# Two transformer blocks on one core: sums cleared elsewhere, expert results accumulated in memory, loads waited for one by one

### Which function is being tuned?

```python
# first block, each of 2 layers (xl latent, xc context)
h = rmsnorm(x, norm1_g) * (1 + scale1) + shift1
mix = concat([mla(h @ w_in), window_attention(...), short_conv(...)])   # latent attention: 6 heads, q and k of 96
x = x + g1 * (mix @ w_o)
h2 = rmsnorm(x, norm2_g) * (1 + scale2) + shift2
aff = softmax(h2 @ router_w); top_aff, idx = top_k(aff.T, 2 * n_tok // 16)   # each of 16 experts picks tokens
y = (silu(xg @ w_gate) * (xg @ w_up)) @ w_down * top_aff
x = x + g2 * zeros.at[idx].add(y)                                        # the sums F
# second block, one layer
ya = rms_norm((softmax(q1 k1) - lam * softmax(q2 k2)) @ v, g_sub) * (1 - lam_init)   # differential, 4 heads
yb = gated_scans(...); yn = neighborhood_attention(q, k, v, rpb)         # bias by relative position, 4 heads
x = x + mod2 * (concat([ya, yb, yn]) @ w_out)
h2 = rms_norm(x, norm2_g) * (1 + mod4) + mod3
group = argmax(h2 @ w_rg + b_rg); top_v, top_i = top_k(logits of the group's 8 experts, 2)
f = sum over the 2 experts of softmax(top_v) * p_group * ((silu(g) * u) @ w_down[e])
out = rms_norm(x + mod5 * f, final_g)
```

### Which lines change?

Clearing F moves from the route to the latent attention (`clear`). In the route the products of modulation groups 0 and 1 are issued between the batches. Attention loads get a semaphore for each use: q and k of a half, bias, v. In the differential attention GpSimd places the bias tables earlier and does the sub-norm's scaling; the gain `g_sub` times (1 - lam_init) is applied in `mix_out` as the scale of a copy out of the transpose. `gated_scans` no longer blanks YB. `dispatch` stores pairs (row, weight) as SLOTS in another order, and X into F; `block_experts` loads all slots at once, weighs its result and adds it into F with an accumulating scatter, one at a time; `collect` and `final_norm` give way to `gather_norm`, which reads F.

```diff
 # spread_attention: loads and waits
+                    if p == 2 and clear:
+                        sp.wait_ge(zeroed, 1)
+                        for t in clear[1]:
+                            sp.dma_start(clear[0][t * 128:(t + 1) * 128, :].rearrange("p (a d) -> p a d", d=256),
+                                         zeros[:, :].unsqueeze(1).broadcast_to([128, D // 256, 256])).then_inc(cleared, 16)
...
-                if q_zero:
-                    sp.wait_ge(blanked, START + (2 if first else 4))
...
-                        if q == 0 and a == 0:
-                            pe.wait_ge(head_in[p], START + n_in[p])
+                        if q == 0:
+                            pe.wait_ge(qk_in[p][a], START + parts_in.get(qk_in[p][a].num, 0))
...
+                    if work[u][2] == 0 and (p == 0 or not v_once):
+                        pe.wait_ge(v_in[p], START + parts_in.get(v_in[p].num, 0))
 # route_choice, SyncE: zeros leave; TensorE: products between batches
-                for t in zero_tiles:
-                    sp.dma_start(F[t * 128:(t + 1) * 128, :].rearrange("p (a d) -> p a d", d=256), zeros[:, :].unsqueeze(1).broadcast_to([128, D // 256, 256])).then_inc(sums_zeroed, 16)
...
                 score(1)
+                mod.products(pe, 0)
                 turn_aff(0)
...
                 back(1)
+                if NB > 2:
+                    score(2)
+                mod.products(pe, 1)
                 turn_aff(1)
...
-                mod.products(pe, 0)
 # diff_attention, GpSimd (place_bias: 10 loads, an add, a store); lam is loaded first, q, k, v under their own semaphores
+                def norm(h):
+                    po.wait_ge(scaled_up, START + h + 1)
+                    po.wait_ge(outed, START + (h + 1) * tiles)
+                    y = YA[:, :, h * A_DV:(h + 1) * A_DV]
+                    nc.gpsimd.tensor_tensor(y, y, roots[:, h * tiles:(h + 1) * tiles].unsqueeze(2).broadcast_to([128, tiles, A_DV]), ALU.mult).then_inc(normed, 1)
...
+                prepare_bias(po)
...
+                place_bias(po, 0)
+                place_bias(po, 1)
+                scale(2)
+                norm(0)
+                place_bias(po, 2)
+                place_bias(po, 3)
+                scale(3)
+                end_bias(po)
 # dispatch
+                sp.dma_start(F[CTX:ROWS, :].rearrange("(t p) d -> p t d", p=128), X[:, CTX_TILES:TILES, :]).then_inc(spilled, 16)
 # block_experts, GpSimd
+                def add_out(i, j, first):
+                    wait_alone(po, y_ready[j], START + i * 2 + 2, passed_po)
+                    nc.gpsimd.tensor_tensor(y[j][:, :], y[j][:, :], og[:, :], ALU.mult).then_inc(weighed[j], 1)
+                    if not first:
+                        wait_alone(po, summed, i * 32 + j * 16, passed_po)
+                        po.sem_inc(freed[1 - j], 1)
+                    nc.gpsimd.tensor_copy(out_idx[j][:, :], rows[:, bass.ds(i * B + j, 1)]).then_inc(out_made[j], 1)
+                    wait_alone(po, weighed[j], i + 1, passed_po)
+                    wait_alone(po, out_made[j], i + 1, passed_po)
+                    po.indirect_dma_start(F, bass.IndirectOffsetOnAxis(ap=out_idx[j][:, :], axis=0), y[j][:, :], None, compute_op=ALU.add).then_inc(summed, 16)
...
+                with po.Fori(0, fewer) as i:
+                    gather(i + 2, 0)
+                    add_out(i, 1, False)
+                    gather(i + 2, 1)
+                    add_out(i + 1, 0, False)
 # block_experts, ScalarE
-                        nc.scalar.activation(y[j][:, c * 512:(c + 1) * 512], acc[c][:, :], ACT.Copy).then_inc(y_ready[j], 1)
-                    act.wait_ge(y_ready[j], START + (i + 1) * 2)
-                    nc.scalar.dma_start(YB[bass.ds((i * B + j) * 128, 128), :], y[j][:, :]).then_inc(stored[j], 16)
+                        wait_alone(act, freed[j], START + i, passed_act)
+                        nc.scalar.activation(y[j][:, c * 512:(c + 1) * 512], acc[c][:, :], ACT.Copy, scale=gates[:, bass.ds(i * B + j, 1)]).then_inc(y_ready[j], 1)
 # second_block
-        collect(nc, "coll", scratch["YB"], dest, gate, gates[0, 5 * D:6 * D], X)
-        final_norm(nc, "final2", X, t["final_g_2"], out)
+        gather_norm(nc, "final2", scratch["F"], t["final_g_2"], out)
 # gather_norm: loads, then squares, root, scaling and store tile by tile
+                for t in range(T):
+                    sp.dma_start(rows[t][:, :], F[CTX + t * 128:CTX + (t + 1) * 128, :]).then_inc(row_in[t], 16)
+                sp.dma_start(gt[:, :], gain.partition_broadcast(128)).then_inc(g_in, 16)
```

More of the change, by code:

```diff
@@ L973, in spread_attention @@
         opened = sem("opened", from_zero=True)
+        if clear:
+            zeros = sb("zeros", [128, 256])
+            zeroed, cleared = sem("zeroed", from_zero=True), sem("cleared")
         if ahead:
@@ L1006, in load, with one @@
                 return
-            def one(dst, src):
+            def one(dst, src, landed):
                 at = 0
                 for part in src if isinstance(src, list) else [src]:
-                    sp.dma_start(dst if not isinstance(src, list) else dst[at:at + part.shape[0], :], part).then_inc(head_in[p], 16)
+                    sp.dma_start(dst if not isinstance(src, list) else dst[at:at + part.shape[0], :], part).then_inc(landed, 16)
                     at += part.shape[0]
-                    n_in[p] += 16
+                    parts_in[landed.num] = parts_in.get(landed.num, 0) + 16
             j = p % 2
-            if p == 0 or not k_once:
-                if q_zero:
[L1018 to L1022, removed]
+            if q_zero and (p == 0 or not k_once):
+                for a in range(2):
+                    one(kT[0 if k_once else j][0][a * DK:(a + 1) * DK, :], k_of(p, a), qk_in[p][0])
             for a in range(2):
-                one(qT[j][a][a * DK:(a + 1) * DK, ntok_q:] if q_zero else qT[j][a][:, ntok_q:], q_of(p, a))
+                if not q_zero:
+                    one(kT[j][a][:, :], k_of(p, a), qk_in[p][a])
+                one(qT[j][a][a * DK:(a + 1) * DK, ntok_q:] if q_zero else qT[j][a][:, ntok_q:], q_of(p, a), qk_in[p][a])
+            for a in range(2):
                 if bias_of is not None:
-                    one(bias_sb[j][a][:, :], bias_of(p, a))
+                    one(bias_sb[j][a][:, :], bias_of(p, a), bias_in[p][a])
             if p == 0 or not v_once:
                 for a in range(2):
-                    one(v[0 if v_once else j][a][:, :, :], v_of(p, a))
+                    one(v[0 if v_once else j][a][:, :, :], v_of(p, a), v_in[p])
         per_pair = len(units)
@@ L1062, in _ @@
                     po.wait_ge(opened, 1)
+                if clear:
+                    nc.gpsimd.memset(zeros[:, :], 0.0).then_inc(zeroed, 1)
+                    po.wait_ge(zeroed, 1)
                 if q_zero:
@@ L1065, in _ @@
                         for a in range(2):
-                            nc.gpsimd.memset(qT[j][a][(1 - a) * DK:(2 - a) * DK, :], 0.0).then_inc(blanked, 1)
-                if first:
-                    po.wait_ge(blanked, START + 2)
+                            nc.gpsimd.memset(qT[j][a][(1 - a) * DK:(2 - a) * DK, :], 0.0).then_inc(blanked[j], 1)
+                if q_zero:
+                    for j in range(1 if first else 0, 2):
+                        po.wait_ge(blanked[j], START + 2)
                 if ahead and ahead.blanks:
@@ L1116, in mix @@
                     pe.wait_ge(outed, START + pt)
+                    p = work[u][0]
+                    if work[u][2] == 0 and (p == 0 or not v_once):
+                        pe.wait_ge(v_in[p], START + parts_in.get(v_in[p].num, 0))
                     bl = blocks(u)
@@ L1301, in load, with mla_attention @@
         return self.w_loads(sp, self.wt, landed)
-def mla_attention(nc, name, RT, V, MT, identity, with_context, ahead):
+def mla_attention(nc, name, RT, V, MT, identity, with_context, ahead, F):
     units = [(CTX + 128 * t, [(0, ROWS)], None) for t in range(LAT_TILES)]
@@ L1592, in _ @@
                 mod.load_small(sp)
-                for n in range(mod.bufs):
-                    mod.load(sp, n)
-                sp.wait_ge(zeroed, START + 1)
-                for t in zero_tiles:
-                    sp.dma_start(F[t * 128:(t + 1) * 128, :].rearrange("p (a d) -> p a d", d=256), zeros[:, :].unsqueeze(1).broadcast_to([128, D // 256, 256])).then_inc(sums_zeroed, 16)
-                for n in range(mod.bufs, N):
+                for n in range(N):
                     mod.load(sp, n)
@@ L2038, in _ @@
                     gate_up(e, 3)
[L2041 to L2081, removed]
 def first_block(nc, t, X, identity, scratch, layer_cols, modulate):
@@ L2190, in diff_attention @@
         mixed = ps("mixed", [128, 512])
-        head_in = [sem(f"head_in{h}") for h in range(heads)]
+        q_in, k_in, v_in = ([sem(f"{n}{h}") for h in range(heads)] for n in ("q_in", "k_in", "v_in"))
```

(112 more changed lines are left out.)

201 lines of the change are left out of this document (107 added, 94 removed).

### What does the profiler show before the change?

How to read it: one execution, slowest core, us unless ns; L and a number is a source line. 1 busy time by engine, 2 the same in 40 slices (tenths; PEclk the granted TensorE clock), 3 DMA queues, 4 the chain that set the end, 5 groups by cost and what they waited for, 6 DMA issues and landing times. The chain is left out here.

```text
span 5211.8 us, 59388 instructions
## 1 busy us (share of the span) xinstructions
PE 4316.4 (83%) x22687; PEld 2833.1 (54%) x22687; DVE 2017.5 (39%) x3760; ACT 1098.2 (21%) x2135; POOL 680.9 (13%) x725
## 2 busy tenths in 40 slices
PE   6997886958999698988859979997757484999993
PEld 4664554436777465555338857774545443444441
DVE  1224553143444222555144431115756613333334
ACT  1113343130111111334121111104533210011101
POOL 0110001202232111000201210001340101000001
PEclk8998998978999899999969989999988595999996
DMA  6113011277775413110089962101252203888884
GB/s 229 46 45 78 1 43 61 89 275 272 237 242 181 129 56 93 21 35 24 25 331 349 333 226 98 47 35 67 63 167 84 94 15 130 318 329 329 327 331 178
DMA packets 339713, 786.37 MB, mean 151 GB/s; under 512 B 61108, under 2 KB 137708, under 8 KB 338248
## 3 DMA queue, kind: packets, MB, share of 16 engines
q1 hardware_dynamic: 306024, 662.31, 35.6%
q0 software_dynamic: 23120, 81.85, 6.2%
q10 hardware_dynamic: 10320, 38.80, 1.9%
HBM read 654.83 MB, written 128.06 MB: 150 GB/s over the span
## 5 line engine op out<-in xcount | busy, mean ns | idle before, releaser
L3157 PE MATMUL bexp_gu<-bexp_wu,bexp_xT 128*128 128x512 f32 x1024 | 454.0, 596 | 11.4 <-DMA bexp_wu<-in_w_expert_up 8.0
L3157 PEld LDWEIGHTS bexp_gu<-bexp_wu,bexp_xT 128*128 128x128 f32 x1024 | 191.9, 191 | 247.3 <-issue 245.6
L3145 PE MATMUL bexp_acc<-bexp_wd,bexp_hid 128*128 128x512 f32 x512 | 225.1, 592 | 1.5 <-ACT bexp_hid L3096 1.5
L617 PE MATMUL p_ring<-p_hT,p_wc 128*128 128x256 f32 x1008 | 221.5, 383 | 5.8 <-DMA p_wc<-in_w_in 5.8
L617 PEld LDWEIGHTS p_ring<-p_hT,p_wc 128*128 128x128 f32 x1008 | 193.1, 192 | 32.9 <-issue 6.2
L1987 PE MATMUL l0exp_acc<-l0exp_wd,l0exp_hid 128*32 128x512 f32 (+1 forms) x512 | 169.5, 594 | 2.6 <-DVE l0exp_hid L2029 2.6
L625 PE MATMUL p_ring<-p_wt,p_hT 128*128 128x400 f32 (+2 forms) x480 | 170.8, 516 | 0.0
L1970 PE MATMUL l0exp_gu<-l0exp_xT,l0exp_wg 128*128 128x160 f32 x1024 | 166.4, 320 | 4.5 <-DVE l0exp_xT L2014 4.5
L1092 PE MATMUL l0mla_scores<-l0mla_kT,l0mla_qT 96*128 96x512 f32 (+1 forms) x312 | 142.4, 544 | 27.0 <-DMA l0mla_v<-V 20.7
L1970 PEld LDWEIGHTS l0exp_gu<-l0exp_xT,l0exp_wg 128*128 128x128 f32 x1024 | 154.6, 204 | 17.8 <-issue 12.6
L3184 DVE TENSOR_SCALAR bexp_ex<-bexp_ex 128x512 f32<-128x512 f32 x32 | 13.7, 427 | 377.3 <-ACT bexp_ex L3110 377.3
(11 more groups left out here) (658 smaller groups left out, 8178.8 us busy)
## 6 DMA issues: line engine op xcount, KB each, us to landing
bexp_wu<-in_w_expert_up SPq DMA_DIRECT2D x32, 4096.0 KB, 19.8
bexp_wd<-in_w_expert_down SPq DMA_DIRECT2D x32, 2048.0 KB, 11.1
l0exp_wg<-in_exp_w_gate SPq DMA_DIRECT2D x16, 2048.0 KB, 8.9
l0exp_wu<-in_exp_w_up SPq DMA_DIRECT2D x16, 2048.0 KB, 13.8
l0exp_wd<-in_exp_w_down SPq DMA_DIRECT2D x16, 2048.0 KB
l1exp_wg<-in_exp_w_gate SPq DMA_DIRECT2D x16, 2048.0 KB, 9.9
l1exp_wu<-in_exp_w_up SPq DMA_DIRECT2D x16, 2048.0 KB, 15.1
l1exp_wd<-in_exp_w_down SPq DMA_DIRECT2D x16, 2048.0 KB
```

Source lines behind the costliest of these rows:

```text
L617: mm = nc.tensor.matmul(out[:, i * PC:(i + 1) * PC], wc[:, k, b * 128:(b + 1) * 128], hT[ch % 2][:, k, :], start=(k == 0), stop=(k == KD - 1))
L3145: mm = nc.tensor.matmul(acc[c][:, :], hid[j][:, f, :], wd[j][:, f, c * 512:(c + 1) * 512], start=(f == 0), stop=(f == KF - 1))
L3157: mm = nc.tensor.matmul(gu[h][:, :], xT[j][:, k, :], wu[j][:, k, h * FF:(h + 1) * FF], start=(k == 0), stop=(k == KD - 1))
```

### How long did it take before?

| what | value |
|---|---|
| median of three runs | 5220.72 us |
| the profiled execution's own time | 5214.28 us |
| its span on the core | 5211.8 us |
| TensorE matmul busy | 4316.4 us (83%) |
| VectorE, ScalarE, GpSimd busy | 2017.5, 1098.2, 680.9 us |
| moved by DMA | 786.37 MB, mean 151 GB/s |
| blocks of the second block's expert loop | 32 |

### Did it help?

New time over old: 0.9848, so faster.

The kernel takes 5139.23 us (median of four runs, 5136.95 to 5146.08) against 5219.76 us before (median of four runs as well), 80.5 us less: a ratio of 0.9848, 95% interval 0.9836 to 0.986. The profiled executions differ by 74.6 us (5211.8 and 5137.2 us). The time lies in the predicted range; the gain is four fifths of the 100 us forecast.

What follows compares the result with a forecast made beforehand. The prediction took five places, each bound by a different wait, with the end the largest term; 27 + 14 + 24 + 10 + 37 - 12 = 100 us gained gave 5121 us, range 5085 to 5165.

Steps and rivals of the forecast that it cites:

- The five gains of the forecast: Neighbourhood attention 27 us, latent attentions 14, routes 24, differential attention 10, and the end after the last expert product 37.
- its three losses: New steps in the dispatch 5 us, sub-norm factor 2 us, accumulating scatter in the expert loop 5 us; 12 together.
- The neighbourhood attention: TensorE's 43.0 us wait falls to 16 us with bias work earlier and scores waiting for q and k alone: 27 gained.
- The latent attentions: TensorE's waits of 21.5 and 20.7 us for v, the last load, give back about 7 us each, 14 together.
- The routes: Waits for modulation weights shrink as zeros leave the queue and two groups multiply between batches: 12 us each, 24 together.
- The end: After the expert loop's last products, 78.9 us of gathering, weighing and normalizing shrink to about 42 us: 37 us gained.
- The expert loop: TensorE waits only 8.0 us for weights, but the accumulating scatter reads F as well as writing it: 5 us lost.
- The way the prediction named to the slower side: Scatters crowd weights or hold result buffers, 4 us in each of 32 blocks, 128 us: about 5249 us; slower given 0.04.
- The dispatch: New steps in the dispatch ahead of the expert loop cost some 5 us.
- The sub-norm factor: The sub-norm factor, applied in the output projection after the change, costs 2 us.
- The differential attention: Freed vector work and the earlier loads in this attention gain 10 us, estimated with no profile row.

### Why was the prediction right, and where its steps were off?

The forecast was 5121 us, in a range from 5085 to 5165, and faster; measured were 5139.23 us, 80.5 us less than before (ratio 0.9848, 0.9836 to 0.986). The direction and the main terms held.

**The main cause.** There is no single one: four parts of similar size make the gain, each measured by taking it back alone. With the clearing of the sums F back in the routes the kernel took 5165.36 us, 26.1 more than with the change; with TensorE waiting again for all loads of an attention's pair 5164.41 us, 25.2 more; with GpSimd's bias tables late in the differential attention 5163.4 us, 24.2 more; with the expert part as before (blocks stored, then gathered, weighed and normalized at the end) 5155.7 us, 16.5 more. They add up to 92 us, so they overlap a little or carry the scatter of the runs.

**What is missing from the 100 us.** By the traces the change gave 74.6 us. The five gains of the forecast, 112 us in all, came to 110.7 us in the traces, and its three losses, 12 us, to 13.7. What is missing lies in stretches that the sum put at nothing: 9.5 us in the bodies of the first block's attentions, 4.4 us in that of the neighbourhood attention, 8.4 us in the stretches between the stages named. That each gain came out within 3 us is partly luck: one had no row behind it, and one held for only one of its two reasons.

**The neighbourhood attention, 27 us forecast: held in size.** TensorE's wait fell by 25.9 us, from 43.0 to 17.1. The larger part is not the finer semaphores but the order on GpSimd: with the bias late and the fine waits kept, it was 53.2 us, as two scalings, VectorE's work before the change, then stood behind the bias. Waiting for all loads makes it 29.1 us. What the prediction left out is that the bias table is needed a little later anyway. VectorE's first addition of it came 4.9 us after the first score instead of 3.3, and then a second one had to wait 1.8 us. Before, VectorE waited for the scores alone, after the change for the load (us in total, times, longest us):

```profile
DVE na_scores L1207 <- PE na_scores L1092: 34.5, 1, 34.5
```

```profile
DVE na_scores L1225 <- DMA na_bias<-BT: 21.1, 2, 19.4
```

From its first score to the next stage the attention took 4.4 us more than before, 134.5 us at a mean granted clock of 0.93 beside 130.1 at 0.95. That size is not sharp: in a run with the same code there, the one with the expert part as before, it was 130.0 us at 0.97.

**The latent attentions, 14 us forecast: the waits held, the stages lost most of it again.** The first waits fell by 13.5 us, from 42.2 to 28.7, but the four attentions of the first block took 9.5 us more in their bodies, 3.0 of it in a second wait for q. Most of the rest goes with the clock. TensorE's busy time for the same numbers of matmuls rose by 8.7 us (258.88, 141.64, 237.12 and 124.46 before; 260.48, 144.57, 239.12 and 126.59 after), and the mean granted clock fell from 0.96, 0.99, 0.98, 0.99 to 0.95, 0.96, 0.97, 0.97 (1.0 is the level of 2.4 GHz, 0.5 that of 1.2 GHz). In the first 20 us of the first window attention, before and after, it is the third number from the end:

```profile
700.80:720.80 20.00, 16.56 (x93) 11.50 (x94) 10.87 (x32) 9.75 (x31) 3.21 (x5) 0.91 0.83 223
```

```profile
700.40:720.40 20.00, 17.09 (x69) 11.60 (x69) 9.63 (x30) 8.38 (x28) 3.20 (x5) 0.69 0.95 233
```

It fell from 0.91 to 0.69; TensorE had stood for 2.7 us ahead of it before and for 4.0 us after. The step that failed is the bodies of these attentions, which the sum put at nothing. The shorter wait is not what costs them: with TensorE waiting again for all loads of a pair, the first waits were 22.2 and 21.7 us, no shorter than before the change, and the four bodies still took 871.8 us, 6.1 more than before. Nor is it the zeros that moved there: with the clearing back in the routes the bodies took 872.2 us.

**The routes, 24 us forecast: held, for one of the two reasons given.** They take 204.4 us instead of 227.5. The prediction credited the zeros that left the queue and the two products between the batches. With the products late again the time was 5139.54 us, no difference; with the zeros back and the products early the routes took 227.7 us. So 9.4 MB less among the transfers of two stages that moved some 330 GB/s is what gave the time. The early products gave nothing. In the first layer they ended the last product 2.8 us sooner after the route's start and VectorE's selection 3.4 us later, and the selection became the end of the route; in the second layer the last product ended 0.2 us sooner. The prediction had named the later selection and counted on a gain all the same.

**The end, 37 us forecast: held.** After the last product 47.2 us remain instead of 83.1, 35.9 less. Up to the end of the final scaling, as the forecast counted, 42.9 us remain of 78.9; it said about 42.

**The expert loop, 5 us of loss forecast: mis-sized.** The prediction counted 5 us for the adding scatter; the loop lost 9.9 us against the old one, and adding by itself costs more: with a scatter that only writes, the kernel took 5120.76 us, 18.5 less, and the loop 710.6 us instead of 726.1 (716.2 before the change). The DMA engines were already 0.87 to 0.88 busy in the loop. The adding scatter brings that to 0.92 at fewer GB/s (326 instead of 330), and TensorE's 17 waits for weights, 22.4 us, all but vanish without it: one of 10.7 us is left, at the start. That is 11.7 of the 15.5 us; TensorE's busy time for the same 1912 matmuls fell by 3.6 us as well (710.0 and 706.4). So the end gives 35.9 us, and a good part of it is paid for 32 times in the loop. The way the prediction named to the slower side, the scatters crowding the weights, was at work, but with some 0.5 us in a block (15.5 us in 32 blocks), not the 4 us that would have turned the result.

The Trainium skill ("Collectives: The Full Stack", section "Stop ④ — SDMA + CCE: where bytes move and the add happens") says of a step of a collective that a DMA engine adds while bytes stream through, read-read-write with "the add free in between". No compute engine adds into F here either. What the runs price is the whole adding transfer against a plain write, and that is not free: the same 24432 packets hold the DMA engines for 7.1% of the span instead of 6.3%, GpSimd's issue takes 1.61 us instead of 1.03, and the kernel 18.5 us more. How much of it is the second read and how much the addition was not separated.

**The dispatch, 5 us of loss forecast: held**, 4.5 us to the first expert product. **The sub-norm factor, 2 us forecast:** no cost; the stage took 141.1 us beside 141.8.

**The differential attention, 10 us of gain forecast:** 12.3 us measured, from 279.5 to 267.2. The forecast had no row for it, so its size was luck. Which of the earlier loads and the scaling moved to GpSimd gave it was not separated. With the bias late the stage took 258.7 us, and 264.1 to 267.2 in the six traces with it early, so the early bias costs it 5.4 to 8.5 us.

What stays open: the granted clock after a stage change was read from the traces and not varied, so what the longer stand at the change costs by itself is not shown, nor which part of the new attention code makes it longer: it was 3.5 to 4.4 us in all seven traces that have that code, and the runs taken here do not separate its parts.

### What carries over to other kernels?

Where a stage is bound by a DMA queue, count the bytes of the queue: moving 9.4 MB of zeros to stages with idle DMA (busy share 0.13 and 0.14) gave 23 us, and multiplying its weights earlier gave nothing, in one of the two stages because the selection on VectorE then ended last. A stage ends with its slowest engine, so look for a chain of loads, work and stores on an idle-looking engine behind the last matmul, and start it earlier. An addition done by the DMA removes a gather at the end, but in a loop whose DMA engines are 0.88 busy each one delays the next weights, here by some 0.5 us in a block of 22 us.

### What did the hardware show that was not expected?

The scaling of the last head, 128 x 1024, ran on VectorE before, beside GpSimd's addition of a bias table; after the change it runs on GpSimd alone. Timeline before:

```profile
3842.07 6.91 POOL L2461 TENSOR_TENSOR da_bt<-da_bt,da_mk 128x3200 f32<-128x3200 f32 x1 [7.02 <-DMA da_bt<-padded]
3842.24 7.82 DVE L2399 TENSOR_TENSOR YA<-YA,da_roots 128x1024 f32<-128x1024 f32 x1
...
3850.10 1.23 DVE L2401 TENSOR_TENSOR YA<-YA,da_gs 128x1024 f32<-128x1024 f32 x1
```

and after:

```profile
3810.57 1.90 POOL L2221 TENSOR_TENSOR YA<-YA,da_roots 128x1024 f32<-128x1024 f32 x1 [41.52 <-DVE da_roots L2394]
```

VectorE's 7.82 us are no work: it ended 1.08 us after GpSimd's instruction (3850.06 and 3848.98), and a like multiplication alone took 1.23 us. It seems to have stood until GpSimd, which had started 0.17 us earlier, was through. The Trainium skill ("SBUF — State Buffer", section "SBUF: two separate sides") calls the port pair that the two engines share an exclusive lock for a whole instruction; the two starts and ends in these rows agree with it. GpSimd did the same scaling in 1.90 us after the change.
